# Reordering values, gate units and one weight split in a two-block network on one core

## The diff under test

In the third mixer, the value products of the first chunk of each head (chunks 0, 4, 8, 12) are no longer issued with that chunk but with the next one, together with its own; the wait for the centring of the head before moves with them. On VectorE, gate units 11 and 12 are taken right after the third head's normalisation, ahead of `add_skip(2)`, and unit 13 right after it; the three splits that stood among those takes now follow them. In the second mixer, the split that belongs to query unit 5 moves from ahead of `probs(a + 5)`, the scaling of the last windowed pair's probabilities, to behind `maxima(a + 6)`.

```diff
 # TensorE, chunk(c)
                 pe.matmul(ps[:, c % 2, 0:T], mbd[:, c, :], xconv[:, c, :], start=True, stop=True).then_inc(qk_ready, 1)
-                if c % 4 == 0 and c:
+                if c % 4 == 0:
+                    return
+                if c % 4 == 1 and c > 1:
 
                     pe.wait_ge(v_centred, c // 4)
-                for st in range(2):
-                    pe.matmul(ps[:, (2, 7)[st], c % 4 * P:c % 4 * P + P],
-                              xpad[:, c % 4, 3 + st * P:3 + st * P + P], bdv[:, c, :], start=True, stop=True)
+                for cv in (c - 1, c) if c % 4 == 1 else (c,):
+                    for st in range(2):
+                        pe.matmul(ps[:, (2, 7)[st], cv % 4 * P:cv % 4 * P + P],
+                                  xpad[:, cv % 4, 3 + st * P:3 + st * P + P], bdv[:, cv, :], start=True, stop=True)
                 if c % 2 == 0:
                     return
 # VectorE, second mixer
                     maxima(a + i)
                     probs(a + i - 1)
-                    ahead(PB["q", i].u)
+                    if i < 5:
+                        ahead(PB["q", i].u)
                     take_q(i + 2)
                 probs(a + 5)
                 pair_low(a + 3)
                 maxima(a + 6)
+                ahead(PB["q", 5].u)
                 pair_low(a + 4)
                 maxima(a + 7)
                 probs(a + 6)
 # VectorE, third mixer, loop over heads
                 if h + 1 < ML_HEADS:
                     decays(h + 1)
-                if h >= 1:
+                if 1 <= h < ML_HEADS - 1:
                     gate_chunks(*Z_BEFORE[h])
+                if h == ML_HEADS - 1:
+                    for c in range(*Z_BEFORE[h]):
+                        ahead(PM["z", c].u)
 ...
                 if h == 2:
-                    add_skip(h)
+                    for c in range(*Z_BEFORE[h + 1]):
+                        if c == Z_BEFORE[h + 1][1] - 1:
+                            add_skip(h)
+                        take(PM["z", c], z_of(c), Rm)
             gated(11, 12)
             add_skip(ML_HEADS - 1)
```

## The computation

```python
# second mixer: 6 pairs of windowed heads, then 2 pairs of memory heads
q, q_mem = split(rmsnorm(x) @ b_w_q)
y_tok = softmax_with_sinks(q @ k_band.T + bias) @ v_band
y_mem = softmax(q_mem @ mem_k.T) @ mem_v
x = x + concat(y_tok, y_mem) @ b_w_out

# third mixer: inner width 2048 = 16 chunks of 128 features, 4 heads of 4 chunks
x_in, z = split(h @ w_in, 2)
x_conv = silu(conv(x_in) + conv_b)
q, k, v = headwise(x_conv, w_q), headwise(x_conv, w_k), headwise(x_in, w_v)
gates = concat(q, k, v) @ w_if + b_if
hh = mlstm_chunkwise(q, k, v, gates)           # normalised per head
out = ((layernorm(hh) * ln_w + skip * x_conv) * silu(z)) @ w_out
```

## Where the time went without the edit

| | |
|---|---|
| median of 3 runs | 953.82 us |
| profiled execution, its own time | 954.67 us |
| its span | 953.0 us |
| TensorE matmul busy | 932.1 us (98%) |
| TensorE weight load busy | 813.8 us (85%) |
| VectorE busy | 666.1 us (70%) |
| ScalarE busy | 531.9 us (56%) |
| chain that ended last, by engine | PE 83%, DVE 11%, ACT 3%, issue 1%, DMA 1% |
| split of a weight unit on VectorE (L1702) | 272 times, mean 1242 ns |
| granted TensorE clock | 0.998 |

### Its profile

The page is one execution under the profiler, slowest core; times in us unless marked ns, Lnnn a source line. Parts: engine busy times, 40 slices in busy tenths (PEclk is TensorE's granted clock), DMA queues, the critical chain, the costliest instruction groups (busy, mean ns, idle before and its releaser), DMA issues.

```text
span 953.0 us, 16067 instructions
## 1 busy us (share of the span) xinstructions
PE 932.1 (98%) x5864; PEld 813.8 (85%) x5864; DVE 666.1 (70%) x1119; ACT 531.9 (56%) x940; POOL 73.1 (8%) x99
## 2 busy tenths in 40 slices
PE   6999999999999999999999999999999999999997
PEld 5999888888888987888888889988999889988885
DVE  4978666555464897665545476996778967588985
ACT  6554465444354677554444357665545754367783
POOL 0100011111110000100000000000020007211100
PEclk9999999999999999999999999999999999999999
DMA  8555557656666323766655653543223665322312
GB/s 297 177 198 170 184 174 236 219 186 216 213 189 202 112 89 111 255 213 212 204 176 198 197 162 109 181 138 122 73 84 111 199 243 199 109 68 86 113 45 93
DMA packets 42811, 156.40 MB, mean 164 GB/s; under 512 B 4956, under 2 KB 5356, under 8 KB 42112
## 3 DMA queue, kind: packets, MB, share of 16 engines
q1 hardware_dynamic: 40320, 146.02, 46.7%
q0 software_dynamic: 1856, 8.52, 2.5%
q10 hardware_dynamic: 576, 1.05, 0.3%
HBM read 154.52 MB, written 1.05 MB: 163 GB/s over the span
## 4 chain that ended last, share of the span: by engine, by line
PE 83%; DVE 11%; ACT 3%; issue 1%; DMA 1%; SPq 0%; ACTq 0%; DVEq 0%
PE ps L736 8%; PE ps L740 8%; PE ps L738 8%; PE ps L554 8%; PE ps L556 8%; PE ps L558 8%; PE ps L501 6%; PE ps L502 6%; PE ps L503 6%; DVE wl L1702 3%; PE ps L1091 2%; PE ps L1045 1%; DVE cacc L2100 1%; PE ps L751 1%; PE ps L1066 1%
## 5 line engine op out<-in xcount | busy, mean ns | idle before, releaser
L1702 DVE TENSOR_TENSOR wl<-raw,wh 128x1024 fp32r<-128x1024 f32 x272 | 333.4, 1242 | 111.9 <-ACT wh L1185 55.3
L1185 ACT ACTIVATE wh<-raw 128x1024 fp32r<-128x1024 f32 x176 | 183.5, 1057 | 102.6 <-DMA raw<-stream_dram 76.4
L501 PE MATMUL ps<-hxa,wh 128*128 128x256 f32 x672 | 197.5, 294 | 9.2 <-DVE hxa L1713 8.7
L502 PE MATMUL ps<-hxa,wh 128*128 128x256 f32 x672 | 191.0, 284 | 0.0
L503 PE MATMUL ps<-hxa,wl 128*128 128x256 f32 x672 | 190.9, 284 | 0.0
L501 PEld LDWEIGHTS ps<-hxa,wh 128*128 128x128 f32 x672 | 129.4, 193 | 17.3 <-issue 12.9
L736 PE MATMUL ps<-wh,hxa 128*128 128x512 f32 x352 | 139.1, 395 | 0.0
L740 PE MATMUL ps<-wl,hxa 128*128 128x512 f32 x352 | 137.3, 390 | 0.0
L738 PE MATMUL ps<-wh,hxa 128*128 128x512 f32 x352 | 137.0, 389 | 0.0
L1359 ACT ACTIVATE wh<-raw 128x1024 fp32r<-128x1024 f32 x96 | 100.0, 1058 | 53.7 <-DMA raw<-stream_dram 35.5
L502 PEld LDWEIGHTS ps<-hxa,wh 128*128 128x128 f32 x672 | 129.7, 193 | 0.1
(11 more groups left out here) (370 smaller groups left out, 1284.8 us busy)
## 6 DMA issues: line engine op xcount, KB each, us to landing
raw<-stream_dram SPq DMA_DIRECT2D x272, 512.0 KB, 4.1
biasm<-bias_dram POOLq DMA_DIRECT2D x12, 192.0 KB, 4.2
w<-w_dram POOLq DMA_DIRECT2D x1, 2048.0 KB, 11.2
mlw<-mlw_dram POOLq DMA_DIRECT2D x1, 1056.0 KB, 6.4
x0T<-xT_dram ACTq DMA_DIRECT2D x4, 256.0 KB, 7.7
x<-x_dram SPq DMA_DIRECT2D x1, 1024.0 KB, 7.8
mem<-memT_dram SPq DMA_DIRECT2D x1, 1024.0 KB, 6.6
grow<-rows_dram POOLq DMA_DIRECT2D x2, 512.0 KB, 4.1
```

Of the source, the lines that this page charges most:

```text
L501: pe.matmul(o, wh[:, w_s, w_cols], act[hi], start=start, stop=False, skip_group_check=True)
L502: pe.matmul(o, wh[:, w_s, w_cols], act[lo], start=False, stop=False, skip_group_check=True)
L1185: act.activation(wh[:, v % RING, :], raw[:, v % RAW, :], ACT.Copy).then_inc(wh_ready, 1)
L1702: dve.tensor_tensor(wl[:, s % RING, :], raw[:, s % RAW, :], wh[:, s % RING, :].bitcast(F32), ALU.subtract).then_inc(wl_ready, 1)
```

## Timing with the edit

The kernel needs nearly the same time, 0.41% less.

The kernel after the change takes 950.45 us (median of 7 runs, 950.19 to 950.79), the kernel before 953.54 us beside it (median of 7, 953.44 to 955.87): 3.1 us between the medians. The ratio is 0.9959 with a 95% interval of 0.9949 to 0.9968, so the gain is 3.0 to 4.9 us. It is faster by over 0.2%.

A forecast was written before the change was run, and what follows sets the result against it. The prediction took TensorE, busy 98% of the span, to bound the kernel. Its gains of 1.8 + 0.8 + 0.5 = 3.1 us off 953.8 gave a forecast of 950.8 us, range 949.9 to 952.4.

The forecast's parts named there:

- TensorE bounds the kernel, so only its waits count: Whole kernel: TensorE busy 98% of the span, so time taken from VectorE counts only where TensorE waits for it.
- The value products sent one chunk later: Third mixer, each head's first chunk: products moved behind the next unit find their bank free; gain 1.1 to 2.3 us, likely 1.8.
- The split behind the scaling in the second mixer: Three-block transposes wait 0.73 us; without the split's 1.2 us ahead, scaling ends in time; gain 0.7 to 1.1 us, likely 0.8.
- The last gate unit: First output product waits 0.4 us (loads 0.6 us) for its taking; takes ahead of three splits end this, likely 0.5 us.
- if no new wait takes its place: Condition on the summed gain of 3.1 us, between 2.2 and 4.0 us: no new TensorE wait replaces the ended ones.
- The rival, that the postponed splits free raw buffers late: Last head's normalisation: later transfers and splits make VectorE fall behind, holding up output products; 956 us; slower by over 0.2%: 0.03.
- The sum: All three places together: 1.8 + 0.8 + 0.5 = 3.1 us off 953.8, between 2.2 and 4.0 us.

## Afterwards

### Why the prediction had the main cause right, and its sum and range wrong

The main cause of the measured gain is the ended wait for the centring in the third mixer. TensorE used to stand in front of a PSUM bank that VectorE was still centring, three times; with the value products sent one chunk later it never does. With that part alone the kernel took 952.76 us against 954.0 us (ratio 0.9981, 0.9972 to 0.9990), and the stretch in which the projections of x run there (from the first to the last product with the scores' weights) went from 61.0 to 58.9 us; with the products moved in the same way but the wait left where it was, the stretch took 60.9 us and the time was 954.56 us. So about 2.0 of the 2.9 us that the change is worth in the trace are this wait.

Point by point:

- **TensorE bounds the kernel, so only its waits count.** Right. No engine's busy time fell by more than 1.5 us; what went were waits.
- **The value products sent one chunk later: 1.8 us expected, between the 1.1 us for which TensorE's matmuls are shown idle and the 2.3 us for which its weight loads are.** Right in mechanism, 2.0 to 2.1 us measured, near the upper bound. The shown idle time of the matmuls understates this wait, because the products before it overlap in the records: the two just ahead of the first such wait last 0.38 us each and take 0.60 us together, so they follow each other after 0.22 us. The Trainium skill, Perfetto Trace Analysis, section "Tensor Engine Instruction (MATMUL, LD_WEIGHTS)", says that TensorE's end times are estimated rather than observed. That fits this trace, where 1.1 us of shown idle time were worth 2.1 us and the loads' 2.3 us were the better measure.
- **The split behind the scaling in the second mixer: 0.8 us expected, 0.5 us measured** (42.4 to 41.9 us, in the whole change and with that part alone). The step that failed was that without the split the scaling ends in time. It still came 0.2 us late, as VectorE now idled 0.49 us for an exponential of ScalarE ahead of it, and with the split at its new place TensorE waited 0.3 us for a low part (the rest of a value beside its rounded high part). With the split behind that low part the stretch took 42.6 us, so its new place is the better one.
- **The last gate unit: 0.5 us expected, 0.3 us measured.** The start of the output products did come 0.7 us sooner (the stretch from the last scores to the last variance product went from 30.2 to 29.5 us), but 0.4 us were given back 18 us later, where an output product now waits for its low part. The condition "if no new wait takes its place" did not hold. The prediction looked for lateness in the last head's sums, in the weights of the next units and in late transfers that hold up VectorE. It left out that ScalarE's high parts do not start sooner with TensorE: the last head's low part, which follows the fifth of them by 5.66 us in both kernels, had 1.07 us of slack before. TensorE running ahead took 0.67 us of it and a late transfer on ScalarE 0.51 us, 1.18 us together. With only the takings of the gate units and their splits reordered the same pair showed, 0.8 us gained and 0.5 us lost.
- **The rival, that the postponed splits free raw buffers late: it did not make the kernel slower.** ScalarE did wait 0.42 us for a transfer there, and this is part of the new wait, but it waited 0.3 us also with only the values moved and 0.5 us with only the split of the second mixer moved, where those three splits stood as before. With one of the three put back it still waited 0.3 us, and so did the output product (0.4 us at the loads). So the late transfer does not need the new order; whether the order adds to it stays open.
- **The sum: 3.1 us expected, between 2.2 and 4.0 us.** The traces give 2.9 us apart from the start of the run, the medians 3.1 us, the ratio 3.0 to 4.9 us, with 3.9 us in the middle. That the sum agrees with the traces and medians is in part luck, as errors cancel: the values gave 0.2 to 0.3 us more, the other two 0.5 us less. The middle of the ratio, taken off the 953.54 us measured beside it, is 949.6 us, 0.3 us below the range. As far as is known, the step that failed there is a term put at nothing without a reason, the start of a run, ahead of everything that the change touches: the range was made of TensorE's waits alone, while in the eight profiled kernels the start took from 42.2 to 44.4 us with the same instructions.
- **Why the ratio is 1.0 us above the traces stays open, with luck in the starts as the likeliest reason.** The seven runs of after stayed within 0.6 us, those of before lay between 953.44 and 955.87 us. The kernel after with one split put back gained 2.5 us by its ratio and 2.7 us by its trace, and its nine runs spread from 950.66 to 952.83 us. The fastest run of after on record (950.19 us) lies 3.0 us under the fastest of before (953.17 us). Only one execution of the kernel after has a trace, so no run shows that all seven started fast by chance.

### What to carry to other kernels

When an in-order engine is busy almost throughout, list its waits and look for each whether work that is ready already can be sent first; a wait behind one more unit of work (here about 2.9 us of it against 0.9 us of waiting) cost nothing here. Take a TensorE wait from the loads' row as well as from the matmuls', and compare stretches cut at products that both kernels share, since differences of half a microsecond drown in the spread of whole runs. Where an engine is let start sooner, ask how much slack the producers of its next inputs have, beyond the first one that it meets, and which of them start no sooner with it.

### What the runs showed of the hardware that was not expected

The start of a run is the noisiest part. Up to the first memory-key product the profiled executions took 42.2 to 44.4 us, and everything behind repeated within 0.2 us where the order was the same. Busy time in two stretches of the start, kernel before (stretch, its length, TensorE, loads, VectorE, ScalarE, GpSimd, granted clock, DMA share, GB/s):

```profile
22.00:24.00 2.00, 1.68 (x15) 1.47 (x14) 1.96 (x6) 1.78 (x4) 0.00 (x0) 1.00 0.32 125
...
40.00:44.00 4.00, 3.21 (x27) 3.24 (x28) 3.97 (x7) 0.95 (x1) 0.00 (x0) 1.00 0.50 145
```

Kernel after:

```profile
22.00:24.00 2.00, 2.00 (x19) 2.00 (x18) 1.87 (x4) 2.00 (x4) 0.00 (x0) 1.00 0.81 250
...
40.00:44.00 4.00, 4.00 (x36) 4.00 (x35) 3.86 (x8) 1.06 (x1) 0.00 (x0) 1.00 0.81 248
```

The clock is the same, and TensorE idles in one execution where it works in the other, with weights, activations and memory all in transfer at 356 to 431 GB/s for most of the time between 8 and 22 us. That points to the landing of transfers, but no run separates it. The Trainium skill, DMA: Bandwidth & Descriptors, section "Latency and other measured facts", states that the access to HBM takes 0.2 us on average and 2 us at high load; no run here shows that figure by itself.
